# The projections' matmuls go through their columns from the last to the first

## The chip, the cores and the metric

The kernel runs on one core of a Trainium2 chip. A core has five engines that work side by side, each through its own list of instructions: TensorE (PE in the profile; PEld is its loading of the stationary operand), VectorE (DVE), ScalarE (ACT), GpSimd (POOL) and SyncE (SP, which here only starts DMAs). They wait for each other by semaphores. The metric is the device time of one execution in microseconds, lower is better.

## The reference, cut to what matters

Three transformer-like blocks over 512 tokens of width 1024, in fp32. The first two:

```
for i in range(2):
    h = rms_norm(x, attn_norm[i])
    q, k, v = split(h @ w_in[i], 3)                  # 1024 -> 3072
    o = stick_breaking_attention(q, k, v) if i == 0 else differential_attention(...)
    x = x + o @ w_out[i]                             # 1024 -> 1024
    h = rms_norm(x, ffn_norm[i])
    x = x + (silu(h @ w_gate[i]) * (h @ w_up[i])) @ w_down[i]      # 1024 -> 2816 -> 1024
```

The third has three branches and a gated merge:

```
u = rmsnorm(x, norm_mix)
pool_v, q, k, v, f_logit, z, xbc, dt_raw, gate_logits = split_columns(u @ w_in)
y_pool = pool_mixer(pool_v, ...) @ p_pool
y_attn = forgetting_attention(q, k, v, f_logit, ...) @ p_attn
y_ssd  = ssd_mixer(z, xbc, dt_raw, ...) @ p_ssd
merged = gates[0] * y_pool + gates[1] * y_attn + gates[2] * y_ssd
x = x + merged @ w_out
x = x + conv_ffn(rmsnorm(x, norm_ffn), ffn_up, ..., ffn_down)
return rmsnorm(x, norm_final)
```

Every `@` with a weight is a projection; these hold nearly all of the arithmetic.

## The kernel before

Activations are kept transposed: channels on the 128 partitions, the 512 tokens along the free dimension. A projection is cut into tiles of 128 output channels. One such tile of weights (`raw`, 1024 x 128, 512 KB, stored as 8 groups of 128 rows) is loaded by SP, rounded by ACT into `w_hi` (line 540), and DVE takes the remainder `w_lo = raw - w_hi` (line 948). [...] There are 361 such tiles, and each of `raw`, `w_hi` and `w_lo` has two buffers, which alternate.

The activations are split in the same way: `h_hi` and `h_lo` for the normalised input, `o_`, `yp_`, `ya_`, `ys_`, `m_` and `gu_` for the inputs of the other projections. `product`, the function that the diff touches, multiplies one tile in three parts: `w_hi` with `hi`, `w_hi` with `lo`, `w_lo` with `hi`. Each part runs over the groups of 128 rows (8 for 1024, 4 for 512), and all of it adds up in one accumulator:

```
acc, wh, wl = lin[v.slot][:, :], w_hi[u.slot], w_lo[u.slot]
```

`lin` are two banks of PSUM, each 128 partitions x 512 fp32, that alternate by product. A matmul has the 128 x 128 weights as the stationary operand, which PE loads first (LDWEIGHTS), and the 128 x 512 activations as the moving operand, whose columns are streamed through; each column that comes in gives one column of the accumulator. The first matmul of a product overwrites the bank, the others add to it. The last one signals `lin_done`, upon which DVE reads the bank and goes on with it, and ACT may round the next weights into the freed `w_hi`.

Between the parts of a product PE does other work: scores, masks and weighted sums of the attentions, transposes, sums over partitions. These have lines of their own, and some of them use plain fp32 (line 2005, for one) in place of fp32r (lines 1859 and 1864). `begin_out` and `end_out` (lines 1807 and 1823), which do the first tiles of an output projection, have matmuls of their own as well. The order of PE's instructions is that of the program, written out by hand, with hardware loops over pairs of heads and tiles (`by_two`).

Of the kernel before, what the change touches and what calls it, by code (L numbers as in the profile page):

```python
# [154 lines left out]
def three_blocks(nc, tables, x, positions, attn_norm, w_in, w_out, q_norm, k_norm, lambda_q1, lambda_k1,  # L155
# [19 lines left out]
    with ctx:  # L175
# [154 lines left out]
        def table(name):  # L330
            n = TABLES.index(name)
            return tab[:, n * P:(n + 1) * P]
# [1429 lines left out]
        def _(pe):  # L1762
# [3 lines left out]
            def product(u, v, hi, lo, k0=0, kts=KT, first=True, last=True, parts=(0, 1, 2), ks=None, late=None, free=None):  # L1766

                acc, wh, wl = lin[v.slot][:, :], w_hi[u.slot], w_lo[u.slot]
                ks = range(kts) if ks is None else ks
                for part in parts:
                    if part == 0:
                        pe.wait_ge(hi_ready, u.of(1, 1))
                        if first:
                            pe.wait_ge(evac, v.of(1, 1) if free is None else free)
                    if part == 2:
                        pe.wait_ge(lo_ready, u.of(1, 1 + CREDIT))
                    for k in ks:  # L1780
                        if late and part < 2 and k == kts - 1:
                            pe.wait_ge(late[0], late[1 + part])
                        ins = pe.matmul(acc, (wh, wh, wl)[part][:, k, :], (hi, lo, hi)[part][:, k0 + k, :],  # L1783
                                        start=first and part == 0 and k == 0, stop=last and part == 2 and k == kts - 1)
                if 2 in parts and ks[-1] == kts - 1:
                    ins.then_inc(lin_done, 1)
# [51 lines left out]
            def stick_breaking(u0, v0, late):  # L1838
# [50 lines left out]
                def linear(n, j, parts=(0, 1, 2), late=None):  # L1889
                    product(n.scale(3) + (u0 + j), n.scale(3) + (v0 + j), h_hi, h_lo, parts=parts, late=late)  # L1890
# [36 lines left out]
                def first_rows(ks):  # L1927
                    for k in ks:
                        pe.wait_ge(x_hi, k + 1)
                        product(At(u0), At(v0), h_hi, h_lo, parts=(0,), ks=[k])  # L1930
# [19 lines left out]
            def differential(u0, v0, late):  # L1950
# [56 lines left out]
                def linear(n, j, parts=(0, 1, 2), late=None):  # L2007
                    product(n.scale(3) + (u0 + j), n.scale(3) + (v0 + j), h_hi, h_lo, parts=parts, late=late)
# [304 lines left out]
            for f in range(KT):  # L2313
# [4 lines left out]
                for b in range(NB):  # L2318
                    ins = pe.transpose(S[f % 4][:, b * P:(b + 1) * P], x_tok[:, b, f * P:(f + 1) * P], table("ident"))
# [83 lines left out]
```

## Time and profile before

| | |
|---|---|
| median of 3 runs | 2204.49 us (2203.92 to 2204.59) |
| profiled execution, span from the first to the last instruction | 2203.0 us |
| PE busy | 2179.0 us, 10,156 matmuls |
| DVE busy | 1366.6 us |
| ACT busy | 794.0 us |
| mean granted clock of TensorE | 0.998 |
| read from HBM | 185.18 MB, 85 GB/s over the span |

The profiled execution has no time of its own beside its span; the span is 1.5 us under the median of the runs. A matmul's duration in the trace reaches from its start to a modelled end, and consecutive matmuls overlap, so that durations must not be added up; the distance from one start to the next is the pace. Types are given by size: f32 stands for fp32r too. A group or piece with "x6" is six instructions of one kind in a row.

### The profile page before, as it was taken

How to read it: one execution, taken by the hardware profiler on the slowest of the kernel's cores; microseconds unless marked ns; L12 is line 12 of the kernel's file. 1: busy time of each engine (PE TensorE's matmuls, PEld its weight loads, DVE VectorE, ACT ScalarE, POOL GpSimd, SP SyncE). 2: the span in 40 equal slices, each digit the busy share in tenths (PEclk: the TensorE clock that was granted, in tenths of full speed). 3: DMA queues.
4: the chain of work that ended last, by engine and by line, in shares of the span. 5: the costliest groups of instructions: out<-in, count | busy, mean ns of one | idle time of the engine just before them, and what ended most of it. 6: DMA issues, size and time to landing. Idle time of an engine off the chain costs nothing.

```text
span 2203.0 us, 28350 instructions
## 1 busy us (share of the span) xinstructions
PE 2179.0 (99%) x10156; PEld 1730.1 (79%) x10156; DVE 1366.6 (62%) x2061; ACT 794.0 (36%) x1161; POOL 0.2 (0%) x4
## 2 busy tenths in 40 slices
PE   8999999999999999999999999999999999999998
PEld 6777788888887777888888877777788888888887
DVE  6666655554448887655554476677855567888733
ACT  5555432222225555322222224457622223222222
POOL 0000000000000000000000000000000000000000
PEclk9999999999999999999999999999999999999999
DMA  4111233333332222333333332222233333333332
GB/s 144 57 57 52 64 96 95 96 98 91 102 91 58 60 63 58 94 98 95 95 94 98 96 79 68 58 69 66 67 102 96 96 101 89 102 95 95 97 99 91
DMA packets 367107, 188.31 MB, mean 85 GB/s; under 512 B 8968, under 2 KB 366265, under 8 KB 367033
## 3 DMA queue, kind: packets, MB, share of 16 engines
q1 hardware_dynamic: 367033, 187.30, 29.7%
q8 instruction: 49, 0.80, 0.1%
q14 instruction: 25, 0.20, 0.0%
HBM read 185.18 MB, written 2.10 MB: 85 GB/s over the span
## 4 chain that ended last, share of the span: by engine, by line
PE 90%; DVE 6%; ACT 2%; issue 2%; DMA 0%; DVEq 0%; SPq 0%; ACTq 0%
PE lin L1783 77%; PE S L1846 1%; PE ob L1877 1%; PE S L1859 1%; DVE conv L1422 1%; PE ob L1993 1%; PE S L1958 1%; ACT w_hi L540 1%; PE lin L1807 1%; PE S L1807 1%; PE S L1864 1%; PE misc L1971 1%; ACT L822 0%; PE S L2124 0%; PE ob L2149 0%
## 5 line engine op out<-in xcount | busy, mean ns | idle before, releaser
L540 ACT ACTIVATE w_hi<-raw 128x1024 fp32r<-128x1024 f32 x361 | 382.1, 1058 | 834.6 <-PE lin L1783 809.8
L948 DVE TENSOR_TENSOR w_lo<-raw,w_hi 128x1024 fp32r<-128x1024 f32 x361 | 441.1, 1222 | 211.8 <-ACT w_hi L540 210.8
L1783 PE MATMUL lin<-h_hi,w_hi 128*128 128x512 f32 x1928 | 495.8, 399 | 0.4
L1783 PE MATMUL lin<-h_lo,w_hi 128*128 128x512 f32 x1928 | 481.8, 392 | 0.0
L1783 PE MATMUL lin<-h_hi,w_lo 128*128 128x512 f32 x1928 | 477.8, 390 | 0.0
L1783 PEld LDWEIGHTS lin<-h_hi,w_hi 128*128 128x128 f32 x1928 | 358.8, 188 | 89.4 <-issue 15.9
L1783 PEld LDWEIGHTS lin<-h_hi,w_lo 128*128 128x128 f32 x1928 | 361.0, 188 | 74.3
L1783 PEld LDWEIGHTS lin<-h_lo,w_hi 128*128 128x128 f32 x1928 | 358.9, 188 | 74.0 <-issue 0.5
L1783 PE MATMUL lin<-gu_hi,w_hi 128*128 128x512 f32 x528 | 131.4, 389 | 0.0
L1783 PE MATMUL lin<-gu_hi,w_lo 128*128 128x512 f32 x528 | 131.4, 389 | 0.0
L1783 PE MATMUL lin<-gu_lo,w_hi 128*128 128x512 f32 x528 | 131.4, 389 | 0.0
L1783 PEld LDWEIGHTS lin<-gu_hi,w_hi 128*128 128x128 f32 x528 | 99.1, 188 | 20.6
L1783 PEld LDWEIGHTS lin<-gu_lo,w_hi 128*128 128x128 f32 x528 | 99.1, 188 | 20.6
L1783 PEld LDWEIGHTS lin<-gu_hi,w_lo 128*128 128x128 f32 x528 | 99.1, 188 | 20.6
L1246 DVE TENSOR_TENSOR up<-lin,rsB 128x512 f32<-128x512 f32 x44 | 30.4, 692 | 134.5 <-PE lin L1783 134.5
L1629 DVE SCALAR_TENSOR_TENSOR cout<-cpad,vec,cout 128x512 f32<-128x512 f32 x88 | 66.2, 752 | 12.0 <-DVE cout L1629 1.5
L1243 DVE TENSOR_TENSOR gate<-lin,rsB 128x512 f32<-128x512 f32 x44 | 30.4, 692 | 69.6 <-PE lin L1783 59.1
L545 ACT ACTIVATE sq<-xt 128x512 f32<-128x512 f32 x32 | 20.3, 635 | 130.8 <-DVE xt L966 94.5
L619 ACT ACTIVATE prob<-S,dmax,q_inv 128x128 f32<-128x128 f32 (+3 forms) x64 | 39.0, 617 | 24.4 <-DVE dmax L1133 24.4
L1593 DVE TENSOR_TENSOR g_raw<-lin,rsB 128x512 f32<-128x512 f32 x21 | 14.5, 692 | 51.3 <-PE lin L1783 51.3
L576 ACT ACTIVATE soft_t<-S 128x256 f32<-128x256 f32 (+3 forms) x32 | 22.7, 708 | 58.7 <-PE S L1849 58.7
L966 DVE TENSOR_TENSOR xt<-lin,xT 128x512 f32<-128x512 f32 x24 | 16.6, 692 | 39.9 <-PE lin L1783 39.9
(384 smaller groups left out, 2172.0 us busy)
## 6 DMA issues: line engine op xcount, KB each, us to landing
raw<-in_w_in_dram SPq DMA_DIRECT2D x108, 512.0 KB, 3.8
raw<-in_w_gate_dram SPq DMA_DIRECT2D x44, 512.0 KB, 3.8
raw<-in_w_up_dram SPq DMA_DIRECT2D x44, 512.0 KB, 3.7
raw<-in_ffn_up_dram SPq DMA_DIRECT2D x44, 512.0 KB, 3.8
raw<-in_w_down_dram SPq DMA_DIRECT2D x32, 512.0 KB, 3.7
raw<-in_w_out_dram SPq DMA_DIRECT2D x24, 512.0 KB, 3.7
raw<-in_ffn_down_dram SPq DMA_DIRECT2D x16, 512.0 KB, 3.7
raw<-in_w_down_dram SPq DMA_DIRECT2D x16, 384.0 KB, 3.4
```

The costliest lines, as they stand in the source:

```text
L540: act.activation(w_hi[u.slot][:, :, :], raw[u.slot][:, :, :], ACT.Copy).then_inc(hi_ready, 1)
L576: act.activation(soft_j, S2[g % 2][:, :, 0:SPAN[j]], ACT.Abs).then_inc(sb_soft_t, 1)
L619: act.activation(prob[i % 2][m][:, 0:N], S[2 * (i % 2) + m][:, 0:N], ACT.Exp, bias=dmax[:, i % 2, m:m + 1], scale=q_inv[n.slot][:, i, m:m ...
L948: dve.tensor_tensor(w_lo[u.slot][:, :, :], raw[u.slot][:, :, :], w_hi[u.slot][:, :, :].bitcast(f32), ALU.subtract).then_inc(lo_ready, 1)
L1243: dve.tensor_tensor(gate[:, :], lin[v.slot][:, :], rsB[:, :], ALU.mult).then_inc(evac, 1)
L1246: dve.tensor_tensor(up[:, :], lin[(v + 1).slot][:, :], rsB[:, :], ALU.mult).then_inc(evac, 1)
L1422: s.did(dve.scalar_tensor_tensor(conv[:, :], convB[:, k:k + SEQ], w[k], conv[:, :], ALU.mult, ALU.add))
L1629: s.did(dve.scalar_tensor_tensor(cout[j][:, :], cpad[j][:, k:k + SEQ], col[k], cout[j][:, :], ALU.mult, ALU.add))
L1783: ins = pe.matmul(acc, (wh, wh, wl)[part][:, k, :], (hi, lo, hi)[part][:, k0 + k, :], start=first and part == 0 and k == 0, stop=last and ...
L1807: ins = pe.matmul(acc[:, :], (wh, wh, wl)[part][:, k, :], (o_hi, o_lo, o_hi)[part][:, k, :], start=part == 0 and k == 0, stop=False, skip_ ...
L1846: pe.matmul(S2[g % 2][:, a, 0:SPAN[j]], kb[n.slot][k, P * j:P * j + P], qb[n.slot][k, P * j:SEQ], start=True, stop=True)
L1859: ins = pe.matmul(S2[g % 2][:, a, 0:SPAN[j]], table_r("neg_from"), part[:, a, OFF[j]:OFF[j] + SPAN[j]], start=False, stop=True, skip_group ...
```

## The change

In `product` the accumulator and the moving operand are both taken with their columns from the last (511) to the first (0). Column j of the activations still lands in column j of the accumulator; what is different is the order in time. Stationary operands, the sequence of instructions, the semaphores, and all other matmuls, those of `begin_out` and `end_out` included, are as before: on every engine the same instructions stand in the same order.

```diff
@@ -1780,7 +1780,7 @@
                     for k in ks:
                         if late and part < 2 and k == kts - 1:
                             pe.wait_ge(late[0], late[1 + part])
-                        ins = pe.matmul(acc, (wh, wh, wl)[part][:, k, :], (hi, lo, hi)[part][:, k0 + k, :],
+                        ins = pe.matmul(acc[:, ::-1], (wh, wh, wl)[part][:, k, :], (hi, lo, hi)[part][:, k0 + k, ::-1],
                                         start=first and part == 0 and k == 0, stop=last and part == 2 and k == kts - 1)
                 if 2 in parts and ks[-1] == kts - 1:
                     ins.then_inc(lin_done, 1)
```

## Rows read from the trace of the kernel before

**Rows 1.** The page: span, busy time of each engine, and PE's granted clock by slice.
```profile
span 2203.0 us, 28350 instructions
...
PE 2179.0 (99%) x10156; PEld 1730.1 (79%) x10156; DVE 1366.6 (62%) x2061; ACT 794.0 (36%) x1161; POOL 0.2 (0%) x4
...
PEclk9999999999999999999999999999999999999999
```

**Rows 2.** The page: the chain that ended last, shares by engine, then by line.
```profile
PE 90%; DVE 6%; ACT 2%; issue 2%; DMA 0%; DVEq 0%; SPq 0%; ACTq 0%
PE lin L1783 77%; PE S L1846 1%; PE ob L1877 1%; PE S L1859 1%; DVE conv L1422 1%; PE ob L1993 1%; PE S L1958 1%; ACT w_hi L540 1%; PE lin L1807 1%; PE S L1807 1%; PE S L1864 1%; PE misc L1971 1%; ACT L822 0%; PE S L2124 0%; PE ob L2149 0%
```

**Rows 3.** Groups by form, line 1783: xcount | busy us, mean ns | idle before.
```profile
L1783 PE MATMUL lin<-h_hi,w_hi 128*128 128x512 f32 x1928 | 495.8, 399 | 0.4
L1783 PE MATMUL lin<-h_lo,w_hi 128*128 128x512 f32 x1928 | 481.8, 392 | 0.0
L1783 PE MATMUL lin<-h_hi,w_lo 128*128 128x512 f32 x1928 | 477.8, 390 | 0.0
...
L1783 PEld LDWEIGHTS lin<-h_hi,w_hi 128*128 128x128 f32 x1928 | 358.8, 188 | 89.4 <-issue 15.9 <-DVE h_hi L975 1.6 <-DVE h_hi L1021 0.4
L1783 PE MATMUL lin<-gu_hi,w_hi 128*128 128x512 f32 x528 | 131.4, 389 | 0.0
...
L1783 PE MATMUL lin<-m_hi,w_hi 128*128 128x512 f32 x64 | 16.0, 389 | 0.0
...
L1783 PE MATMUL lin<-yp_hi,w_hi 128*128 128x512 f32 x32 | 9.0, 402 | 0.0
```

**Rows 4.** Waits of the whole span: who waited for line 1783: us in total, times, longest.
```profile
ACT w_hi L540 <- PE lin L1783: 809.8, 230, 6.0
...
DVE up L1246 <- PE lin L1783: 134.5, 44, 3.1
```

**Rows 5.** Waits of PE itself, its three longest, same columns.
```profile
PE ob L2312 <- DMA rows<-in_attn_norm_dram: 3.6, 1, 3.6
PE misc L2222 <- ACT xs L800: 3.1, 2, 1.9
PE S L2319 <- DMA x_tok<-in_x_dram: 2.6, 1, 2.6
```

**Rows 6.** Timeline of PE, 599 to 604 us: start us, us, instructions of one piece.
```profile
599.83 1.52 PE L1783 MATMUL lin<-gu_hi,w_hi 128*128 128x512 f32 x6
601.19 1.52 PE L1783 MATMUL lin<-gu_lo,w_hi 128*128 128x512 f32 x6
602.55 1.52 PE L1783 MATMUL lin<-gu_hi,w_lo 128*128 128x512 f32 x6
```

**Rows 7.** The chain of work, 590 to 640 us: start us, us, what.
```profile
589.80 50.32 PE lin L1783 x222
```

**Rows 8.** Timeline of PE, 54.5 to 56 us: rounded fp32 matmuls of other widths.
```profile
54.64 0.34 PE L1859 MATMUL S<-soft_hi,exact 128*128 128x384 f32 x1
...
55.16 0.34 PE L1859 MATMUL S<-soft_lo,exact 128*128 128x384 f32 x1
55.33 0.28 PE L1864 MATMUL S<-soft_hi,exact 128*128 128x256 f32 x1
...
55.69 0.28 PE L1864 MATMUL S<-soft_lo,exact 128*128 128x256 f32 x1
```

**Rows 9.** Groups by form, line 1859: count | busy us, mean ns | idle before.
```profile
L1859 PE MATMUL S<-soft_lo,exact 128*128 128x512 f32 x16 | 6.3, 396 | 0.0
```

**Rows 10.** Timeline of PE, 696.4 to 697.5 us: plain fp32 matmul, line 2005.
```profile
696.60 1.02 PE L2005 MATMUL S<-o_sq,tab 128*128 128x512 f32 x2
```

**Rows 11.** Groups by form, PE: plain fp32 and paired 64-row matmuls.
```profile
L2005 PE MATMUL S<-o_sq,tab 128*128 128x512 f32 x16 | 8.2, 590 | 0.0
...
L2127 PE MATMUL S<-c_fox,exact 64*128 64x512 f32 x8 | 3.2, 791 | 0.0
...
L2127 PE MATMUL S<-c_fox,exact 64*128 64x256 f32 x8 | 1.9, 464 | 0.0
```

## Prediction

> **What bounds the kernel now.** I read the page first. [...] Next I asked who waits for whom. The other engines wait for line 1783 (ACT, before it rounds the next weight tile, for 809.8 us in all) [rows 4], while PE's own three longest waits are 3.6, 3.1 and 2.6 us [rows 5]. So nothing but PE's own pace sets the time in the projections, and a change of that pace goes straight into the end.
>
> How many matmuls does the change touch? The moving tile h gives 3 x 1928, gu 3 x 528, each of o, m and ys 3 x 64, each of yp and ya 3 x 32 (one row of a kind stands in the group; the others of its kind have the same counts) [rows 3]. That is 5784 + 1584 + 576 + 192 = 8136 of the 10,156. All have 512 columns and the full 128 x 128 array.
>
> How long does one last where it counts? The 389 ns beside each is from its start to its modelled end, and neighbours overlap. What counts is from start to start. In the timeline three pieces of six begin at 599.83, 601.19 and 602.55 us: 1.36 us for six, 226.7 ns each [rows 6]. The chain gives the same over a longer stretch, 50.32 us for 222, again 226.7 ns [rows 7]. [...] That the columns do set the pace is seen in narrower matmuls of the same rounded type: four of 384 columns begin 0.173 us apart ((55.16 - 54.64) / 3), four of 256 columns 0.12 us apart [rows 8]. [...]
>
> **The change, part by part.** No instruction is added, removed or moved, on any engine; DMAs, semaphores and waits are what they were. Three things could cost or save.
>
> *The reading of the moving tile from column 511 down to 0.* No matmul of the trace reads a long run downwards, so there is no row for the price. [...]
>
> *The writing of the accumulator from the last column down to the first.* Here there is no row at all. Each pair of columns that follow each other in time are still neighbours in memory (511 then 510), and an accumulating matmul meets each column 512 columns after the one before it did, as now.
>
> The bounds for both are taken together, since one matmul streams at the slower of its two ends. [...] From above: the trace shows two slower rates for the same 512 columns. The plain (not rounded) fp32 matmul of line 2005 starts its second instruction 1.02 - 0.59 = 0.43 us after its first [rows 10, 11], that is 0.84 ns a column, half the rate. The slowest are the 64-row matmuls of line 2127, which run two at a time: 791 ns for 512 columns and 464 for 256, or 1.28 ns a column [rows 11]. At the first rate the change costs 8136 x (430 - 226.7) ns = 1654 us, at the second 8136 x (654 - 226.7) ns = 3477 us. A cost that doesn't grow with the columns (a first access that falls badly) has its nearest row in line 1859: the same shape of matmul into another bank, 396 ns against 389 [rows 9, 3]. That is 7 ns, times 8136 = 57 us.
>
> I take nothing, for both directions. The reason is the nearness of the addresses: a reader or writer that serves neighbours together serves them in either order if it goes by where they lie.
>
> *What waits for the end of a product.* DVE reads an accumulator only after the last matmul's semaphore, so it does not matter which columns come last. Nothing is late that was early.
>
> The sum: 2203.0 us of the profiled execution + 0 = 2203.0. The median of the runs, 2204.49, is 1.5 us more; on that scale I predict 2204.5 us.
>
> [...]
>
> **Rivals.**
>
> *Half rate (the other side).* If PE's path to the accumulator, or from the moving tile, takes two neighbouring columns at once and does so only for a step of plus one, each column goes alone. The row nearest to that is 0.84 ns a column [rows 10]. Everything that is hidden now stays hidden, and all of it falls on PE: 2203.0 + 1654 = 3857 us, 3859 on the runs' scale. It decides from the first matmul: there is no cover, since PE is at 99%. [...] The slower bound would be 5680 us.
>
> *A small fixed cost per matmul.* Each nanosecond is 8.1 us, 0.37%, so even one would show. Up to the 7 ns above: 2205 to 2262 us. For it: the first access of each matmul is now at the other end of a row, next to another tile's first column. Against it: the row of 512 columns begins and ends at an even place, so nothing is cut differently.
>
> [...]
>
> *The change doesn't do what it says.* Two reversals cancel in the result, and a builder could drop them. In the built program both patterns carry offset 511 and step minus one, so it is not so; the time would be that of no change anyway.
>
> **How the numbers follow.** No change: 0.73. Half rate or worse: 0.17. A small fixed cost: 0.07. A gain: 0.03. About 0.2% (4.4 us) is what a measurement of this kernel can tell from no change. So faster 0.03, the same 0.73, slower 0.17 + 0.07 = 0.24. The range takes in no change, with a little under it for the scatter of executions (2198), and the whole of the small fixed cost (2262): 0.80 of the chance. Half rate lies far outside and is not reached for.
>
> **What would show it.** In the profile after, line 1783 should again start every 226.7 ns (three pieces of six 1.36 us apart), last 389 ns, and be 77% of the chain; the loads should last 188 ns; PE should be at 99% and at the same clock. Half rate would show at once as starts 430 ns apart and a duration near 590. A fixed cost would show as 228 to 234 ns between starts, with the number of columns making no difference. What makes me wrong is a rate that goes by the sign of the step.

## The result, and the profile after

The changed kernel takes 2249.83 us (median of 4 runs), the kernel before 2204.35 us (4 runs): a ratio of 1.0207, with a 95% interval of 1.0195 to 1.0219. It is slower by 45.5 us.

The page of the changed kernel (span; busy time of each engine; granted clock by slice; the chain by engine and by line) answers to [rows 1, 2]:

```profile
span 2248.7 us, 28350 instructions
...
PE 2227.1 (99%) x10156; PEld 1733.3 (77%) x10156; DVE 1366.6 (61%) x2061; ACT 792.1 (35%) x1161; POOL 0.2 (0%) x4
...
PEclk9999999999999999999999999999999999999999
...
PE 91%; DVE 5%; ACT 2%; issue 1%; DMA 0%; DVEq 0%; SPq 0%; ACTq 0%
PE lin L1783 79%; PE S L1846 1%; PE ob L1877 1%; PE S L1859 1%; PE S L1958 1%; DVE conv L1422 1%; PE ob L1993 1%; ACT w_hi L540 1%; PE lin L1807 1%; PE S L1807 1%; PE S L1864 1%; PE misc L1971 1%; ACT L822 0%; PE S L2124 0%; PE ob L2149 0%
```

PE is busy for 48.1 us more, at the same granted clock (0.999 in this profile, 0.998 in the one before), in the same number of instructions; DVE and ACT do what they did. PE's idle time went from 24.0 us (2203.0 - 2179.0) to 21.6 us, since a slower PE waits a little less. 48.1 - 2.4 = 45.7 us, which is all that the span grew by.

The groups of line 1783 after, against [rows 3] (count | busy us, mean ns of one):

```profile
L1783 PE MATMUL lin<-h_hi,w_hi 128*128 128x512 f32 x1928 | 505.4, 405 | 0.2
L1783 PE MATMUL lin<-h_lo,w_hi 128*128 128x512 f32 x1928 | 493.5, 399 | 0.0
L1783 PE MATMUL lin<-h_hi,w_lo 128*128 128x512 f32 x1928 | 490.3, 398 | 0.0
...
L1783 PEld LDWEIGHTS lin<-h_hi,w_hi 128*128 128x128 f32 x1928 | 358.6, 188 | 98.0 <-issue 15.5
...
L1783 PE MATMUL lin<-gu_hi,w_hi 128*128 128x512 f32 x528 | 135.0, 397 | 0.0
```

A matmul of gu is 8 ns longer (397 against 389), one of h 6 to 8 ns. The weight load is as long as before, 188 ns. The pace itself is in the timeline of PE (start us, us, instructions of one piece) and in the chain from 600 to 650 us, against [rows 6, 7]:

```profile
611.79 1.56 PE L1783 MATMUL lin<-gu_hi,w_hi 128*128 128x512 f32 x6
613.19 1.56 PE L1783 MATMUL lin<-gu_lo,w_hi 128*128 128x512 f32 x6
614.59 1.56 PE L1783 MATMUL lin<-gu_hi,w_lo 128*128 128x512 f32 x6
```

```profile
599.82 50.40 PE lin L1783 x216
```

Three pieces of six begin 1.40 us apart, 233.3 ns from start to start in place of 226.7; the chain has 50.40 us for 216, the same. So from start to start it is 6.7 ns more than it was. 8136 of them would make 54 us. It is 48.1 us because some matmuls of h were slow before already: the mean of h_hi with w_hi was 399 ns where that of gu was 389 [rows 3], and it grew by 6 ns only.

### The profile page after: what moved, and what is told of

It is laid out like the page before. It is cut to its first block, busy times and chain, and to the rows that moved or that the text cites. A ratio compares the mean times of both kernels' runs of the same rounds, so it can differ in the third digit from the quotient of the medians.

```text
span 2248.7 us, 28350 instructions
## 1 busy us (share of the span) xinstructions
PE 2227.1 (99%) x10156; PEld 1733.3 (77%) x10156; DVE 1366.6 (61%) x2061; ACT 792.1 (35%) x1161; POOL 0.2 (0%) x4
## 4 chain that ended last, share of the span: by engine, by line
PE 91%; DVE 5%; ACT 2%; issue 1%; DMA 0%; DVEq 0%; SPq 0%; ACTq 0%
PE lin L1783 79%; PE S L1846 1%; PE ob L1877 1%; PE S L1859 1%; PE S L1958 1%; DVE conv L1422 1%; PE ob L1993 1%; ACT w_hi L540 1%; PE lin L1807 1%; PE S L1807 1%; PE S L1864 1%; PE misc L1971 1%; ACT L822 0%; PE S L2124 0%; PE ob L2149 0%
## 5 line engine op out<-in xcount | busy, mean ns | idle before, releaser
L1783 PE MATMUL lin<-h_hi,w_hi 128*128 128x512 f32 x1928 | 505.4, 405 | 0.2
L1783 PE MATMUL lin<-h_lo,w_hi 128*128 128x512 f32 x1928 | 493.5, 399 | 0.0
L1783 PE MATMUL lin<-h_hi,w_lo 128*128 128x512 f32 x1928 | 490.3, 398 | 0.0
```

The costliest lines, as they stand in the source:

```text
L1783: ins = pe.matmul(acc[:, ::-1], (wh, wh, wl)[part][:, k, :], (hi, lo, hi)[part][:, k0 + k, ::-1], start=first and part == 0 and k == 0, st ...
```

## The experiments

Two theories, both the author's guesses, run against each other in the later expectations. Theory one: the downward read of the activations meets the load of the next weights in the same part of the memory. The loads run beside the matmuls: in the profile before there are 10,156 of each, PEld is busy for 1730.1 us and PE for 2179.0 [rows 1]. Theory two: a downward read costs its 6.7 ns by itself.

**Which side?** One run reads downwards and writes upwards, the other the reverse.

```diff
-ins = pe.matmul(acc, (wh, wh, wl)[part][:, k, :], (hi, lo, hi)[part][:, k0 + k, :],
+ins = pe.matmul(acc, (wh, wh, wl)[part][:, k, :], (hi, lo, hi)[part][:, k0 + k, ::-1],        # e1_read
+ins = pe.matmul(acc[:, ::-1], (wh, wh, wl)[part][:, k, :], (hi, lo, hi)[part][:, k0 + k, :],  # e2_write
```

> Only the moving operand is read downwards; the accumulator is written upwards, so the tokens come out in the wrong order and the output isn't the reference's. If the 6.7 ns per matmul belong to the reading, line 1783 starts every 233.3 ns and the span is near 2249 us. If they belong to the writing, 226.7 ns and about 2203 us. If each side costs a part, something between.

> Only the accumulator is written downwards, the moving operand is read upwards; the tokens come out in the wrong order and the output isn't the reference's. If the cost belongs to the writing, 233.3 ns from start to start and about 2249 us; if it belongs to the reading, 226.7 ns and about 2203 us. The two runs together say whether the two costs add up or the larger of them counts.

Reading downwards alone: 2249.99 us against 2204.52 (ratio 1.0207, 95% interval 1.0177 to 1.0237; the brackets that follow have the same two). Writing downwards alone: 2203.73 us (0.9998, 0.9986 to 1.0009). The chain from 590 to 640 us, first with the read reversed, then with the write reversed:

```profile
589.95 50.17 PE lin L1783 x215
```

```profile
589.94 50.09 PE lin L1783 x221
```

50.17 / 215 = 233.3 ns; 50.09 / 221 = 226.7 ns. All of the cost is on the reading side. The writing side costs nothing.

**Fixed, or by the width?** The projections are as before, and the attention's matmuls of several widths go downwards.

```diff
-pe.matmul(S2[g % 2][:, a, 0:SPAN[j]], ..., part[:, a, OFF[j]:OFF[j] + SPAN[j]],
+pe.matmul(S2[g % 2][:, a, 0:SPAN[j]][:, ::-1], ..., part[:, a, OFF[j]:OFF[j] + SPAN[j]][:, ::-1],   # L1859; likewise L1846, L1849, L1864, L1993, L2005
```

> The projections are as before; the matmuls of lines 1846, 1859, 1864, 1993 and 2005 and the masks of line 1849 go downwards on both sides. In before, lines 1859 and 1864 start about 232, 174 and 118 ns apart at 512, 384 and 256 columns, line 1993 432 and 322 ns at 512 and 384. If the cost is fixed per matmul, each grows by about 6.7 ns whatever the width; if it goes by the columns, by 6.7, 5 and 3.3 ns. If it belongs to the rounded type alone, lines 1993 and 2005 (plain fp32, half the pace) don't move. The whole time changes by less than 2 us.

One execution: 2203.58 us. The timeline of PE with the four matmuls of 512 columns downwards:

```profile
61.03 0.39 PE L1859 MATMUL S<-soft_hi,exact 128*128 128x512 f32 x1
61.26 0.40 PE L1859 MATMUL S<-soft_lo,exact 128*128 128x512 f32 x1
61.50 0.40 PE L1859 MATMUL S<-soft_hi,exact 128*128 128x512 f32 x1
61.73 0.40 PE L1859 MATMUL S<-soft_lo,exact 128*128 128x512 f32 x1
61.97 0.34 PE L1864 MATMUL S<-soft_hi,exact 128*128 128x384 f32 x1
```

and the same four of the kernel before, upwards:

```profile
60.99 0.39 PE L1859 MATMUL S<-soft_hi,exact 128*128 128x512 f32 x1
...
61.92 0.34 PE L1864 MATMUL S<-soft_hi,exact 128*128 128x384 f32 x1
```

Downwards (61.97 - 61.03) / 4 = 235 ns, upwards (61.92 - 60.99) / 4 = 232.5 ns, at a resolution of 2.5 ns: neither the fixed 6.7 ns nor, in the narrower ones, a share of it is there. Over the whole trace such starts are 232.0 ns apart upwards and 232.5 downwards on average; in line 1864, 174.2 and 175.0 ns at 384 columns, 118.6 and 117.0 at 256. The plain fp32 matmuls did not move at all (line 2005 lasts 590 ns either way). Both forms of the expected cost, fixed or by the width, are missing here. The run also shows something that I had looked past: upwards, these matmuls were at 232.5 ns already. By the addresses that the kernel gives its tiles, their weights, a fixed table, lie 288 bytes away from the place within 512 bytes at which their activations lie; in the projections, weights and activations both lie at the same place. The 512 bytes are the author's measure, the 128 columns of one load: from one matmul of a part to the next the weights are 512 bytes further and the activations 2048, and the pace stays at 226.7 ns.

**What about the downward walk costs?** Four blocks of 128 columns from the last to the first; then groups of four columns (16 bytes), once with the groups downwards and once with the columns inside a group downwards.

```diff
+acc.rearrange("p (b c) -> p b c", c=128)[:, ::-1, :]     # e4_blocks128, the moving operand likewise
+acc.rearrange("p (b c) -> p b c", c=4)[:, ::-1, :]       # e9_lines_down
+acc.rearrange("p (b c) -> p b c", c=4)[:, :, ::-1]       # e10_in_line_down
```

> The 512 columns are taken in four blocks of 128, the last block first, but upwards within each block, on both sides. If any descending step costs (a jump back from one block to the next), there are three of them per matmul instead of 511: a cost by the step gives near 0, about 2203 us; a cost per matmul for a pattern that begins at the far end gives 6.7 ns and 2249 us; a cost for each jump to a far address could be more than that.

> Both sides go downwards in groups of four columns (16 bytes), but upwards within a group. Theory one: the walk through the memory is the downward one, so 233.3 ns and 2249 us, or near it. Theory two, if the cost hangs on the sign of the step from column to column: three of four steps are upward, so most of the cost goes, 226.7 to 229 ns, 2204 to 2220 us.

> The groups of four columns follow upwards, but within a group the columns go downwards, on both sides. Theory one: the walk is the upward one, so 226.7 ns and 2204 us. Theory two, if the sign of the step counts: three of four steps are downward, 231 to 233.3 ns, 2235 to 2249 us.

Blocks of 128: 2203.85 us (0.9999, 0.9987 to 1.001). Groups of four downwards: 2249.99 us (1.0209, 1.0179 to 1.0238). Downwards inside the groups only: 2204.52 us (1.0002, 0.999 to 1.0013). The chains from 590 to 640 us, in this order:

```profile
589.80 50.32 PE lin L1783 x222
```

```profile
589.89 50.17 PE lin L1783 x215
```

```profile
589.82 50.32 PE lin L1783 x222
```

226.7, 233.3 and 226.7 ns. So it is not the sign of the step from column to column (three of four steps are downward in the last, and it is free), and not every beginning away from column 0 (the blocks of 128 begin at column 384). What costs is going down from one group of four to the next. Why the blocks of 128 are free stays open between two readings: 128 columns are 512 bytes, so at every moment this read stands at the same place within 512 bytes as the upward read does; it may be free for that, or for its long upward stretches. A read that begins at another place within 512 bytes and then goes upwards was not tried, so a first access that falls badly is ruled out for column 384 alone. One more run asks for the length, with another block size in each part of a product:

```diff
+c = (16, 32, 64)[part]     # e14_blocks; blocks downwards, columns upwards inside
```

> Blocks of columns from the last to the first, upward within a block: 16 columns (64 bytes) in the part w_hi with hi, 32 in w_hi with lo, 64 in w_lo with hi. Blocks of 4 cost the full 6.7 ns, blocks of 128 nothing. Theory one: what counts is the walk over a stretch as long as the load lasts, so the cost falls from 16 to 64 columns, with 16 near the full 6.7 ns and 64 near nothing. Theory two, if each jump down costs the same: 31, 15 and 7 jumps against the 127 of blocks of four, so 1.6, 0.8 and 0.4 ns.

2239.08 us (1.0158, 1.0129 to 1.0188). The timeline of PE; w_hi with hi has blocks of 16, gu_lo blocks of 32, w_lo blocks of 64:

```profile
602.06 2.00 PE L1784 MATMUL lin<-gu_hi,w_lo 128*128 128x512 f32 x8
603.89 2.03 PE L1784 MATMUL lin<-gu_hi,w_hi 128*128 128x512 f32 x8
605.76 2.02 PE L1784 MATMUL lin<-gu_lo,w_hi 128*128 128x512 f32 x8
607.62 2.00 PE L1784 MATMUL lin<-gu_hi,w_lo 128*128 128x512 f32 x8
```

1.87 / 8 = 234 ns with blocks of 16, 1.86 / 8 = 232.5 with 32, 1.83 / 8 = 229 with 64, and 226.7 with 128 in the run above. Over the three down projections the means are 233.3, 232.6 and 230.3 ns. A price for each jump down is out: 31 jumps cost what 127 cost. What blocks of 64 cost by themselves is not shown: start by start, the eight at 602.06 us are 226, 236, 229, 232, 231, 226, 227 and 227 ns apart, so the last three are at the free pace again, and 229 is the mean of a pace that is still settling after the part before it, which had other blocks.

**Is the weight load the partner?** The four weight tiles are moved against the activations within 512 bytes, once with the downward matmul and twice with the upward one.

```diff
-w_hi = [fixed(f"w_hi{s}", [P, KT, P], f32r) for s in range(2)]
-w_lo = [fixed(f"w_lo{s}", [P, KT, P], f32r) for s in range(2)]
+w_tiles, w_at = [], 0
+for name, at in (("w_hi0", 0), ("w_hi1", 64), ("w_lo0", 128), ("w_lo1", 256)):     # e13: 32, 96, 192, 384
+    top[0] += at - w_at
+    w_tiles.append(fixed(name, [P, KT, P], f32r))
+    w_at = at
+...                                     # all that lies behind is moved by 512 bytes
```

> The change as it is, but the four weight tiles no longer start at the same place within 512 bytes as the activations: w_hi0 stays, w_hi1 is moved by 64 bytes, w_lo0 by 128 and w_lo1 by 256. [...] Theory two (a downward read costs 6.7 ns by itself): every tile stays at 233.3 ns and the total at 2249 us.

> The kernel before, upward, with the same four shifts of the weight tiles. Theory one: some of the shifted tiles become slower than 226.7 ns (line 1859, whose weights lie 288 bytes off the activations within 512, starts every 229 to 235 ns in before), so the total is above 2204 us. Theory two: 226.7 ns for all, 2204 us.

> The kernel before, upward, with the weight tiles moved against the activations by 32 (w_hi0), 96 (w_hi1), 192 (w_lo0) and 384 bytes (w_lo1) within 512. Theory one: each place has a pace of its own between 226.7 and about 240 ns, and the total lies above 2204 us as it did with 0, 64, 128 and 256 (2231 us). If some place is better than none, starts below 226.7 ns would show in one of the tiles. Theory two has no place for a shift: 226.7 ns, 2204 us.

Downward with the shifts: 2250.86 us (1.0212, 1.0183 to 1.0242), the time of the change without them. Three pieces of six still begin 1.40 us apart, and over the three down projections the mean is 233.3 or 233.4 ns in each of the four tiles:

```profile
612.72 1.56 PE L1788 MATMUL lin<-gu_hi,w_hi 128*128 128x512 f32 x6
614.12 1.56 PE L1788 MATMUL lin<-gu_lo,w_hi 128*128 128x512 f32 x6
615.52 1.56 PE L1788 MATMUL lin<-gu_hi,w_lo 128*128 128x512 f32 x6
616.92 2.03 PE L1788 MATMUL lin<-gu_hi,w_hi 128*128 128x512 f32 x8
```

Upward with the same shifts: 2231.47 us (1.0124, 1.0095 to 1.0154). In the timeline of PE (line 1783 is 1788 in these kernels, 1784 in those with blocks of 16 to 64 and with narrow weights) products with tiles 1 and 0 alternate; which is which follows from counting on from the first product of the down projection, unit 76, which has tile 0:

```profile
601.38 2.02 PE L1788 MATMUL lin<-gu_hi,w_hi 128*128 128x512 f32 x8
603.24 2.03 PE L1788 MATMUL lin<-gu_lo,w_hi 128*128 128x512 f32 x8
605.11 2.01 PE L1788 MATMUL lin<-gu_hi,w_lo 128*128 128x512 f32 x8
606.96 1.52 PE L1788 MATMUL lin<-gu_hi,w_hi 128*128 128x512 f32 x6
608.32 1.53 PE L1788 MATMUL lin<-gu_lo,w_hi 128*128 128x512 f32 x6
609.68 1.56 PE L1788 MATMUL lin<-gu_hi,w_lo 128*128 128x512 f32 x6
611.07 2.03 PE L1788 MATMUL lin<-gu_hi,w_hi 128*128 128x512 f32 x8
```

In the product with w_hi0, which was not moved, 12 matmuls take 2.72 us (606.96 to 609.68), 226.7 ns each. In w_hi1, moved by 64 bytes, 16 take 3.73 us: 233 ns. In w_lo1 (by 256) 8 take 1.85 us: 231 ns; in w_lo0 (by 128) 6 take 1.39 us: 232 ns. Over the 72 products of the three down projections the means are 226.8 ns (with hi) and 227.5 (with lo) for w_hi0, 232.8 and 233.3 for w_hi1, 230.7 for w_lo1 and 232.5 for w_lo0. With 32, 96, 192 and 384 bytes no tile is left at the old place, and the time is 2246.37 us (1.0191, 1.0162 to 1.0221):

```profile
605.04 2.03 PE L1788 MATMUL lin<-gu_hi,w_hi 128*128 128x512 f32 x8
606.91 2.03 PE L1788 MATMUL lin<-gu_lo,w_hi 128*128 128x512 f32 x8
608.78 2.03 PE L1788 MATMUL lin<-gu_hi,w_lo 128*128 128x512 f32 x8
610.65 1.56 PE L1788 MATMUL lin<-gu_hi,w_hi 128*128 128x512 f32 x6
612.05 1.57 PE L1788 MATMUL lin<-gu_lo,w_hi 128*128 128x512 f32 x6
613.45 1.54 PE L1788 MATMUL lin<-gu_hi,w_lo 128*128 128x512 f32 x6
614.83 2.04 PE L1788 MATMUL lin<-gu_hi,w_hi 128*128 128x512 f32 x8
```

Here 16 matmuls of w_hi1 take 3.74 us (234 ns), 8 of w_lo1 1.87 us (234 ns), 12 of w_hi0 2.80 us (233 ns) and 6 of w_lo0 1.38 us (230 ns). An upward kernel thus loses most or all of the 6.7 ns too when its weights lie elsewhere, and nothing but the place of the weights was changed. That ACT and DVE write the moved tiles is not the reason: in the run before this one, the product with the unmoved w_hi0 kept its pace, 226.8 and 227.5 ns on average, while they filled the moved w_hi1 and w_lo1. So the pace hangs on the order in which the activations are read, and, upwards, on the place of the weights. That the two reads meet, and that 226.7 ns is a favourable meeting, is the reading that fits both; it is not shown, since no run moved the activations, and the place of the weights could count by itself. One pair of numbers speaks for the meeting: read in blocks of 64 from the last to the first, the activations are at every moment 256 bytes away, within 512, from where the upward read is, and that part came to 230.3 ns on average, as the tile moved by 256 bytes came to 230.7, though both means hold some settling.

**Does the load's length set the price?** Parts of the correction terms are left out, so that two of the three parts have narrow weights.

```diff
+M = P if part == 2 and k == kts - 1 else (P, 32, 64)[part]
+ins = pe.matmul(acc[0:M, :], (wh, wh, wl)[part][:, k, 0:M], (hi, lo, hi)[part][:, k0 + k, :],   # e11; e12 with ::-1 on acc and the moving operand
```

> The control for the next run, upward as before. It leaves out part of the small corrections: w_hi with lo is done for 32 of the 128 output channels, w_lo with hi for 64 (the last matmul of a product for all), so that in these two parts the weight loads are 32 and 64 columns long in place of 128. [...]

> The same narrow weight loads, downward; the same corrections are left out. Theory one (the downward read is held up by the weight load beside it): the excess over the upward control goes by the length of the load, 6.7 ns at 128 columns of weights, 3.3 at 64, 1.7 at 32. Theory two (the downward read costs by itself): 6.7 ns at every width.

Upward 2225.88 us (1.0098, 1.0069 to 1.0128), downward 2248.44 us (1.0201, 1.0171 to 1.023). Timelines of PE, upward and then downward:

```profile
603.63 1.54 PE L1784 MATMUL lin<-gu_hi,w_hi 128*128 128x512 f32 x6
605.01 1.54 PE L1784 MATMUL lin<-gu_lo,w_hi 128*32 128x512 f32 x6
606.39 1.54 PE L1784 MATMUL lin<-gu_hi,w_lo 128*64 128x512 f32 x6
607.77 1.98 PE L1784 MATMUL lin<-gu_hi,w_hi 128*128 128x512 f32 x8
609.59 2.02 PE L1784 MATMUL lin<-gu_lo,w_hi 128*32 128x512 f32 x8
```

```profile
610.58 1.56 PE L1784 MATMUL lin<-gu_hi,w_hi 128*128 128x512 f32 x6
611.98 1.56 PE L1784 MATMUL lin<-gu_lo,w_hi 128*32 128x512 f32 x6
613.38 1.56 PE L1784 MATMUL lin<-gu_hi,w_lo 128*64 128x512 f32 x6
614.78 0.40 PE L1784 MATMUL lin<-gu_hi,w_hi 128*128 128x512 f32 x1
```

Downward it is 1.40 us for six, 233.3 ns, at all three widths. Upward it is 1.38 us, 230 ns: the control lost half of the 6.7 ns although its loads were shorter (on average 134 ns at 64 columns and 108 at 32, against 188 at 128), where no more than 226.7 ns had been expected. Where the weights have their 128 columns, this is settling after the narrow parts: the six starts at 603.63 us are 235, 229, 232, 231, 227 and 226 ns apart, and the eight at 607.77 us take 1.82 us, 227.5 ns. Over the three down projections the upward means are 229.0 ns with 128 columns of weights, 229.9 with 64 and 231.5 with 32. The excess of the downward run over them is 4.3, 3.4 and 1.8 ns, where theory one had 6.7, 3.3 and 1.7. At 64 and 32 columns that is near, but because the control became slower: the downward pace itself does not fall with a shorter load, at any width. With a control that moved, the pair does not settle whether the load holds up the downward read; that 233.3 ns stands at all three widths is what it shows.

## Why the prediction was right, and where its likeliest case was wrong

The time lies in the range, but not in the case that was called likeliest, which was 2204.5 us. That the range held is in part luck: its upper end rests on 7 ns per matmul from a row that had them for another reason. Step by step:

- *What bounds the kernel.* Right: PE is busy for 99% of the span [rows 1], and the whole change of PE's pace came out at the end, but for 2.4 us of waits that a slower PE covers.
- *The writing side costs nothing.* Right, shown by the run that reverses the write alone: 2203.73 us against 2204.52. The two ends were rightly taken together: both reversed take 2249.83 us, no more than the reading alone, 2249.99.
- *The reading side costs nothing.* This is the step that failed: "I take nothing, for both directions", because a reader that serves neighbours together serves them in either order. It does serve neighbours in either order (the run with the groups of four read upwards and each group downwards is free, 2204.52 us and 226.7 ns), but going down from group to group is not free: 6.7 ns per matmul. It is not the rate by the sign of the step either, which the prediction named as what would make it wrong: downwards inside the groups cost nothing. No row of the kernel before stood behind the step, as the prediction says of both sides.
- *Half rate.* Excluded: 233.3 ns, not 430. The slower bound beside it, 1.28 ns a column, was misread: in the kernel before, the pairs of line 2127 start about 30 ns after a pair of line 2124 that lasts 589 ns (at 1333.96 and 1333.93 us, for one), so their 791 ns also hold the time of that pair and are no pace.
- *A small fixed cost per matmul.* The rival that came true in size: 7 ns from line 1859's 396 against 389, where 397 was measured. The first access that falls badly, named there for its cause, was a guess, and no run shows one: the blocks of 128 begin at column 384 and start every 226.7 ns (other places were not tried). Nor is the cost one that every downward matmul has: line 1859 starts every 232.0 ns upwards and every 232.5 downwards. In the runs with moved weights, upward projections started every 230 to 234 ns on average in the moved tiles. The row chosen for the bound, with its weights 288 bytes off and 232.0 ns already, looks like one of these rather than like a first access; no run moved the weights of line 1859 itself, so that is the author's estimate.
- *A gain.* It had 0.03 of the chance, and none came. No run shows how much of the 226.7 ns could be saved. As a steady pace it is the least that the projections had in any run here, in a kernel whose weights and activations begin at the same place within 512 bytes. Moving the weights alone costs 27 to 42 us, where the change costs 45.5.

What stays open is why the downward read costs its 6.7 ns, and why it never found a favourable place. Neither four places of the weights nor three lengths of their load moved it from 233.3 ns, as theory two has it, while the upward pace (230 to 234 ns once the weights were moved), the free blocks of 128 (226.7 ns) and line 1859 (232.0 and 232.5 ns) go with theory one. Shifts of the projections' weights by anything but 64, 128 and 256 bytes were not tried downwards.

## What to carry to other kernels

If columns have to be reversed on the way through a matmul, do it where the accumulator is written, not where the moving operand is read; here the one was free (2203.73 us against 2204.52) and the other cost 2% (2249.99 us). In a kernel whose time is back-to-back matmuls with a weight load each, the place of the weight tiles is a setting worth up to 3% of the pace (226.7 to 234 ns here): look at the distance from start to start, and where it is above the best that the kernel has anywhere, a shift of the tiles is worth a try. No run here gained by one: every shift away from the activations' place lost. When two settings alternate every few matmuls, read the starts one by one before taking a mean for a price: the eight behind the mean of 229 ns here lay between 226 and 236. A duration that differs by 2% between two matmuls of one shape (396 against 389 ns here) is a finding to follow up, not a bound to read off.

## What the runs showed of the hardware that was not expected

- The pace of a matmul depends on where the weights lie that are loaded beside it. With the same instructions, an upward matmul of 512 columns started every 226.7 ns with the weights at the activations' place within 512 bytes, and every 230 to 234 ns on average with them 32 to 384 bytes off. The load kept its 188 to 189 ns on average in both runs with moved weights, and the matmul gave way.
- A matmul with fewer columns of weights can be slower: with 64 and 32 of them in two of the three parts, the upward matmuls of the down projections started every 229.9 and 231.5 ns on average, in place of 226.7. These matmuls also write fewer rows of the accumulator, so the shorter load is not singled out.
- The pace does not change at once. In the same run, back at 128 columns of weights, the eight starts at 607.77 us are 232, 231, 227, 226, 227, 227, 226 and 226 ns apart.
